# Stick-breaking prompt units: next scores ahead of the present values

### What is the reference?

```python
def stick_breaking(q, k, v, q_pos, k_pos):
    z = jnp.einsum('bqhd,bkhd->bhqk', q.astype(jnp.float32), k.astype(jnp.float32)) * (HEAD_DIM ** -0.5)
    mask = k_pos[None, :] < q_pos[:, None]
    log_1m = jnp.where(mask, jax.nn.log_sigmoid(-z), 0.0)
    tail = lax.cumsum(log_1m, axis=log_1m.ndim - 1, reverse=True) - log_1m
    a = jnp.where(mask, jnp.exp(jax.nn.log_sigmoid(z) + tail), 0.0)
    o = jnp.einsum('bhqk,bkhd->bqhd', a, v.astype(jnp.float32))
    return o.astype(v.dtype)
```

### What was edited?

TensorE makes the scores of unit u + 1 ahead of the values of unit u, waiting for each bank until ScalarE has read the weights of u from it. The mask of bank A is put behind the scores of bank B. The loop over i runs three times and the last two units are written out. ScalarE copies the output of a unit behind the first logarithm of the next one, and VectorE makes the output's low part behind the next unit's first sum.

```diff
@@ -694,7 +694,7 @@
                 act.wait_ge(vrows_out, n + 1)
                 nc.scalar.activation(vR[0:width(t), t, :], V_BANKS[n][0:width(t), :], ACT.Copy).then_inc(vrows_ready, 1)
 
-            def sb_logs(u, order, wid):
+            def sb_logs(u, order, wid, out=None):
 
                 for n, bank in enumerate(order):
                     cs = slice(BANK[bank], BANK[bank] + wid[bank])
@@ -702,6 +702,8 @@
                     nc.scalar.activation(sp[:, cs], sp[:, cs], ACT.Exp).then_inc(e_ready, 1)
                     if n:
                         ln(u, n - 1, order, wid)
+                    if n == 1 and out:
+                        out()
                     if isinstance(u, int) and u == 0 and n == 2:
                         take_v_rows(0)
                 ln(u, 2, order, wid)
@@ -760,11 +762,18 @@
                     gt = gate[:, (i % 2) * 4 + j, :]
                     nc.scalar.activation(gt, gt, ACT.Sigmoid).then_inc(gate_ready, 1)
 
+            def take_out(i, q):
+
+                act.wait_ge(sbo_out, i * 2 + (3 + q))
+                own = slice(q * HD, (q + 1) * HD)
+                nc.scalar.activation(ob_hi[own, i, 0:SEQ], att[0:HD, 3, :], ACT.Copy).then_inc(sbo_hi, 1)
+                nc.scalar.activation(ob_lo[own, i, 0:SEQ], att[HD:P, 3, :], ACT.Copy).then_inc(ob_low, 1)
+
             def sb_pair(i, with_gates=True, stage=True):
 
                 for q in range(2):
                     u = i * 2 + (2 + q)
-                    sb_logs(u, PROMPT_ORDER, PROMPT_W)
+                    sb_logs(u, PROMPT_ORDER, PROMPT_W, out=(lambda: take_out(i, 0)) if q else (lambda: take_out(i - 1, 1)) if with_gates else None)
                     if q or not with_gates:
                         round_next(i + 5, 2 * q)
                     else:
@@ -776,15 +785,11 @@
                     round_next(i + 5, 2 * q + 1)
                     if stage:
                         stage_high(i + 1, q)
-                    act.wait_ge(sbo_out, u + 1)
-                    own = slice(q * HD, (q + 1) * HD)
-                    nc.scalar.activation(ob_hi[own, i, 0:SEQ], att[0:HD, 3, :], ACT.Copy).then_inc(sbo_hi, 1)
-                    nc.scalar.activation(ob_lo[own, i, 0:SEQ], att[HD:P, 3, :], ACT.Copy).then_inc(ob_low, 1)
-
             sb_pair(0, with_gates=False)
             with act.Fori(1, 3) as i:
                 sb_pair(i)
             sb_pair(3, stage=False)
+            take_out(3, 1)
             sigmoids(3)
 
 
@@ -1153,11 +1158,13 @@
                 dve.wait_ge(sp_hi_ready, u * 3 + (n + 1))
                 nc.vector.tensor_tensor(sp_lo[:, cs], sp[:, cs], sp_hi[:, cs].bitcast(F32), ALU.subtract).then_inc(sp_split, 1)
 
-            def sb_sums(u, order, wid, adds):
+            def sb_sums(u, order, wid, adds, out=None):
 
                 added = 0
                 for n in range(3):
                     added = sb_add(u, n, order, wid, adds, added)
+                    if out and n == 0:
+                        out()
                     sb_split(u, n, order, wid)
 
             for u in range(2):
@@ -1221,9 +1228,7 @@
                     if w:
                         dve.wait_ge(a_split, 3 * w)
                     magnitudes(u, PROMPT_ORDER, PROMPT_W)
-                    if w:
-                        take_ob((w - 1) // 2, (w - 1) % 2)
-                    sb_sums(u, PROMPT_ORDER, PROMPT_W, PROMPT_ADDS)
+                    sb_sums(u, PROMPT_ORDER, PROMPT_W, PROMPT_ADDS, out=(lambda: take_ob((w - 1) // 2, (w - 1) % 2)) if w else None)
                     if q:
                         take_gate(i, 2)
                     else:
@@ -1859,46 +1864,62 @@
                 if u:
                     sample_values(u)
 
-            def prompt_scores(q):
+            def prompt_scores(q, free=None):
 
                 def qk(kb, out, q0, start=False, stop=False):
                     acc(out, k_st[q][:, kb * P:(kb + 1) * P], q_hi[q][:, q0:SEQ], start=start)
                     return acc(out, k_st[q][:, kb * P:(kb + 1) * P], q_lo[q][:, q0:SEQ], stop=stop)
 
+                def bank_free(n):
+
+                    if free is not None:
+                        pe.wait_ge(a_hi_ready, free + n)
+
                 strict = mask2[:, P:2 * P]
+                bank_free(1)
                 acc(att[:, 1, 0:P], ident_b[:], strict, start=True)
                 acc(att[:, 1, 256:384], ident_b[:], strict)
+                bank_free(2)
                 acc(att[:, 2, 0:P], ident_b[:], strict, start=True)
-                acc(att[:, 0, 0:P], ident_b[:], strict, start=True)
                 qk(2, att[:, 1, 0:256], 256)
                 qk(3, att[:, 1, 256:384], 384, stop=True).then_inc(z_out, 1)
+                bank_free(3)
+                acc(att[:, 0, 0:P], ident_b[:], strict, start=True)
                 qk(1, att[:, 2, 0:384], 128, stop=True).then_inc(z_out, 1)
                 qk(0, att[:, 0, :], 0, stop=True).then_inc(z_out, 1)
 
+            def prompt_unit(i, q, more=True):
+
+                u = i * 2 + (2 + q)
+                number = first_panel(i + 5) + 2 * q
+                panel(number, slot4(2 * q), 0, a_hi, a_lo)
+                panel(number + 1, slot4(2 * q + 1), 1, a_hi, a_lo, part=(0, 4))
+                tails(u, PROMPT_ORDER, prompt_tails,
+                      before_last=lambda: panel(number + 1, slot4(2 * q + 1), 1, a_hi, a_lo, part=(4, 6)))
+                panel(number + 1, slot4(2 * q + 1), 1, a_hi, a_lo, part=(6, KT))
+                if more:
+                    pe.wait_ge(kq_ready, i * 2 + (q + 2))
+                    prompt_scores(1 - q, free=i * 6 + 3 * q)
+                pe.wait_ge(sbo_taken, u)
+                pe.wait_ge(v_ready, i + 1)
+                for n, kbs in enumerate(((2, 3), (1,), (0,))):
+                    pe.wait_ge(a_split, i * 6 + (3 * q + n + 1))
+                    for kb in kbs:
+                        _, c, q0, w = PROMPT_KB[kb]
+                        v = v_st[:, kb, q].rearrange("p a n -> p (a n)")
+                        acc(att[:, 3, q0:SEQ], v, sp_hi[:, c:c + w], start=kb == 2)
+                        got = acc(att[:, 3, q0:SEQ], v, sp_lo[:, c:c + w], stop=kb == 0)
+                got.then_inc(sbo_out, 1)
+
             pe.wait_ge(tile_taken, 44)
-            with pe.Fori(0, 4) as i:
+            pe.wait_ge(kq_ready, 1)
+            pe.wait_ge(a_ready, 6)
+            prompt_scores(0)
+            with pe.Fori(0, 3) as i:
                 for q in range(2):
-                    u = i * 2 + (2 + q)
-                    pe.wait_ge(kq_ready, i * 2 + (q + 1))
-                    pe.wait_ge(a_ready, u * 3)
-                    prompt_scores(q)
-                    number = first_panel(i + 5) + 2 * q
-                    panel(number, slot4(2 * q), 0, a_hi, a_lo)
-                    panel(number + 1, slot4(2 * q + 1), 1, a_hi, a_lo, part=(0, 4))
-                    tails(u, PROMPT_ORDER, prompt_tails,
-                          before_last=lambda: panel(number + 1, slot4(2 * q + 1), 1, a_hi, a_lo, part=(4, 6)))
-                    panel(number + 1, slot4(2 * q + 1), 1, a_hi, a_lo, part=(6, KT))
-                    pe.wait_ge(sbo_taken, u)
-                    pe.wait_ge(v_ready, i + 1)
-
-                    for n, kbs in enumerate(((2, 3), (1,), (0,))):
-                        pe.wait_ge(a_split, i * 6 + (3 * q + n + 1))
-                        for kb in kbs:
-                            _, c, q0, w = PROMPT_KB[kb]
-                            v = v_st[:, kb, q].rearrange("p a n -> p (a n)")
-                            acc(att[:, 3, q0:SEQ], v, sp_hi[:, c:c + w], start=kb == 2)
-                            got = acc(att[:, 3, q0:SEQ], v, sp_lo[:, c:c + w], stop=kb == 0)
-                    got.then_inc(sbo_out, 1)
+                    prompt_unit(i, q)
+            prompt_unit(3, 0)
+            prompt_unit(3, 1, more=False)
 
             pe.wait_ge(sbo_taken, 8)
             for n in range(KT):
```

### What does the profiler show before the change?

How to read it: one execution, slowest core, us unless ns; L and a number is a source line. 1 busy time by engine, 2 the same in 40 slices (tenths; PEclk the granted TensorE clock), 3 DMA queues, 4 the chain that set the end, 5 groups by cost and what they waited for, 6 DMA issues and landing times.

```text
span 824.5 us, 15910 instructions
## 1 busy us (share of the span) xinstructions
PE 813.7 (99%) x6154; PEld 798.6 (97%) x6154; DVE 618.9 (75%) x1073; ACT 388.1 (47%) x668; POOL 295.2 (36%) x213
## 2 busy tenths in 40 slices
PE   9999999999999999999999999999999999999996
PEld 7999999999999999999999999999999999999995
DVE  4687876356879999876338988488966889488996
ACT  5657775244667758544342333233332333323532
POOL 2562222225545545344434300651035300552330
PEclk9999999999999999999999999999999999999999
DMA  9653112451112211143313113531134113412203
GB/s 285 240 165 99 52 52 66 153 166 52 53 53 87 65 51 51 51 169 125 103 55 100 52 52 104 153 102 53 51 107 147 51 51 102 147 57 78 75 2 115
DMA packets 68416, 78.16 MB, mean 95 GB/s; under 512 B 2536, under 2 KB 65040, under 8 KB 67984
## 3 DMA queue, kind: packets, MB, share of 16 engines
q1 hardware_dynamic: 68080, 76.92, 28.9%
q10 hardware_dynamic: 288, 0.60, 0.2%
HBM read 70.15 MB, written 8.93 MB: 96 GB/s over the span
## 4 chain that ended last, share of the span: by engine, by line
PE 91%; DVE 6%; issue 1%; ACT 1%; DMA 1%; DVEq 0%; SPq 0%; ACTq 0%
PE pan L1560 59%; PE pan L1775 12%; PE att L1775 11%; PE att L1713 1%; PE att L1686 1%; PE pan L1616 1%; PE att L1703 1%; PE att L1560 1%; DVE xT L1393 1%; DMA x_rows<-in_x_sample 1%; PE att L1855 1%; PE pan L1646 1%; DVE sq_sum L1492 0%; PE att L1742 0%; DVE x_out L1479 0%
## 5 line engine op out<-in xcount | busy, mean ns | idle before, releaser
L473 POOL TENSOR_TENSOR w_lo<-raw,w_hi 128x512 fp32r<-128x512 f32 x160 | 222.8, 1416 | 416.0 <-ACT w_hi L813 178.4
L1560 PE MATMUL pan<-a_hi,w_hi 128*128 128x288 f32 x624 | 134.0, 296 | 0.0
L1560 PE MATMUL pan<-a_lo,w_hi 128*128 128x288 f32 x624 | 133.4, 295 | 0.0
L1560 PE MATMUL pan<-a_hi,w_lo 128*128 128x288 f32 x624 | 132.8, 294 | 0.0
L1560 PE MATMUL pan<-h_lo,w_hi 128*128 128x288 f32 x512 | 109.5, 296 | 0.0
L1560 PE MATMUL pan<-h_hi,w_hi 128*128 128x288 f32 x512 | 109.4, 295 | 0.0
L1560 PE MATMUL pan<-h_hi,w_lo 128*128 128x288 f32 x512 | 108.8, 294 | 0.0
L1560 PEld LDWEIGHTS pan<-a_hi,w_hi 128*128 128x128 f32 x624 | 99.7, 188 | 1.0
L1560 PEld LDWEIGHTS pan<-a_hi,w_lo 128*128 128x128 f32 x624 | 100.0, 188 | 0.0
L1560 PEld LDWEIGHTS pan<-a_lo,w_hi 128*128 128x128 f32 x624 | 99.5, 188 | 0.0
L1775 PE MATMUL pan<-F_hi,w_hi 128*128 128x288 f32 x320 | 95.4, 298 | 0.6 <-DVE xT L1393 0.6
(11 more groups left out here) (279 smaller groups left out, 1750.5 us busy)
## 6 DMA issues: line engine op xcount, KB each, us to landing
raw<-in_w_in SPq DMA_DIRECT2D x34, 512.0 KB, 4.8
raw<-in_w_up SPq DMA_DIRECT2D x32, 512.0 KB, 4.5
raw<-in_w_down SPq DMA_DIRECT2D x32, 512.0 KB, 4.7
raw<-in_w_out SPq DMA_DIRECT2D x8, 512.0 KB, 4.1
x_spill<-xT SPq DMA_DIRECT2D x1, 2304.0 KB, 7.0
xT<-x_spill SPq DMA_DIRECT2D x1, 2304.0 KB, 10.4
x_rows<-in_x_prompt SPq DMA_DIRECT2D x4, 512.0 KB, 6.8
raw<-in_w_pa SPq DMA_DIRECT2D x4, 512.0 KB, 4.4
```

What stands on the lines that cost most here:

```text
L473: last = nc.gpsimd.tensor_tensor(w_lo[:, slot, k:k + 4, :], raw[:, rs, k:k + 4, j * P:(j + 1) * P], w_hi[:, slot, k:k + 4, :].bitcast(F32) ...
L1560: got = nc.tensor.matmul(out[:, h, 0:HALF], w, x[:, h * HALF:(h + 1) * HALF], start=first and n == 0, stop=last and n == 2)
```

### What were the times without the change?

| what | value |
|---|---|
| time, median of 3 runs | 827.5 us (826.42 to 828.25) |
| time of the profiled execution | 826.33 us |
| its span | 824.5 us |
| TensorE (PE) busy | 813.7 us, 99% |
| VectorE (DVE) busy | 618.9 us, 75% |
| ScalarE (ACT) busy | 388.1 us, 47% |
| GpSimd (POOL) busy | 295.2 us, 36% |
| prompt units | about 206 to 350 us of the span |

### Faster or slower?

Run time stayed within half a per cent, up by 0.21%.

The kernel became slower. The median is 828.7 us against 826.96 us for the kernel before, timed beside it on the same chip; the ratio is 1.0021, with a 95% interval of 1.0015 to 1.0027, or about 1.7 us. One of the 20 executions after, at 1324.85 us with a granted clock of 0.556, was in a slow state and is left out of the ratio (without it the median is 828.61 us). The profiled execution has a span of 826.4 us (824.5 before).

A forecast was written before the change was run, and what follows sets the result against it. The prediction took TensorE, busy for all 18.00 us of a unit, to set the pace. From 827.5 us it took 1.5 us (values) and 0.4 us (unit's border), giving 825.6 us, range 822.5 to 829.0.

The forecast's parts named there:

- That TensorE sets the pace: In the eight units of about 18 us, TensorE is busy all 18.00 us, VectorE 17.24; only gaps between matmuls can go.
- The gap at the values closes: Value matmuls' wait for VectorE's low part of the last weights closes in seven of eight units: 1.5 of 1.7 us.
- some of the gaps at the unit's border: Some of TensorE's shorter gaps at the unit's border may go too, allowed at 0.4 us.
- VectorE may idle for some 0.4 us in a unit: With the output work moved, VectorE may stand idle during ScalarE's first logarithm, some 0.4 us in a unit.
- most of it fits into a slack of 0.35 us: VectorE's last split ends at 290.51, TensorE wants it at 290.86; most of VectorE's delay fits into that 0.35 us.
- The strongest way to the other side: VectorE becomes the pace, its 0.4 us and a semaphore wait reaching TensorE in seven units: 830 us; slower by over 0.2%: 0.17.

### Why was the prediction wrong?

Main cause: moving VectorE's output work behind the next unit's first sum made VectorE's way to the last split of a unit longer by more than the slack that it had, so that VectorE held TensorE up in four of seven rounds, where it had done so in one. A round runs from one block of values and scores in TensorE's list to the next; a split is the low part for which TensorE waits ahead of the tails. Before, the output work filled the time in which ScalarE takes the first exponential and logarithm of the unit. Behind the first sum it no longer does: VectorE waits 0.41 us in the long unit that was compared, the operations behind the wait run at another time and take 0.57 us longer in sum, and the last split comes 0.98 us later (13.07 against 12.09 us from the first magnitude), where 0.35 us was free. TensorE's round there took 18.45 us against 17.76. With TensorE's new order kept and nothing else changed the kernel took 826.45 us; with that order and VectorE's output work alone moved, 829.41 us. With TensorE's order as before and the output moved on both engines it took 829.29 us, against 827.02 us for the kernel before.

Point by point:

- **That TensorE sets the pace, being busy for all of the unit.** This held for the kernel before in six of its seven rounds (17.76 to 17.86 us), but in one, of 18.87 us, TensorE already waited for VectorE. And it says nothing about the room on VectorE, which stood at 17.24 of 18.00 us in the same window.
- **The gap at the values closes, worth 1.5 us, and some of the gaps at the unit's border, 0.4 us.** The mechanism was right: the wait at the values fell from 1.7 to 0.2 us, and the 2.0 us at the border are gone. The worth was over-estimated. With TensorE's order alone the kernel was 0.12% faster (0.03 to 0.21%; 826.45 against 827.02 us), 0.6 us, or 1.0 us over the seven rounds of its trace, instead of 1.9. These gaps are idle time of the weight load, some 0.5 us in a round, and closing them shortened a round by 0.2 us, since matmuls already loaded went on meanwhile, as far as the profile shows: in the window that the prediction read they are busy for 18.00 of 18.00 us.
- **VectorE may idle for some 0.4 us in a unit.** Right for the last four units, 0.41 us each in the trace; in the three before them, where the scores come earlier against VectorE's work, it was 0.74 to 1.55 us.
- **That most of it fits into a slack of 0.35 us.** This is the step that failed, and it turned the sign. The delay was put at 0.4 us and taken to end there, but the stretch from the first magnitude to the last split grew by 0.98 us: 0.41 us of wait and 0.57 us of VectorE's work that took longer. That a mere shift lengthens this work is shown with 0.41 us of useless work put ahead of it and its order left alone: the same stretch grew by 0.78 us (that kernel took 829.72 us, of which about 1.3 us is a wait behind the last unit). And the slack was read from one unit: in the one before it the last split ended at 273.05 us and TensorE wanted it at 273.10, and in the one behind it TensorE already waited 0.78 and 0.17 us.
- **The strongest way to the other side: VectorE becomes the pace, 830 us.** That is what happened, at 828.7 us, since the closed gaps pay a part of it back. The measured time lies inside the stated range, but on the side of this rival: the forecast's own account, a gain, did not come about.

ScalarE's output copies put back its later logarithms, but VectorE waited for none of them: in the trace all its waits for a logarithm stand ahead of a unit's first sum. What stays open is whether the wait of 0.41 us would have cost anything without the longer work, and how much of the longer work follows from the wait and how much from the new order of VectorE's operations. A kernel with the output work cut in two, half of it ahead of the first sum, had nearly as much waiting in all (5.9 against 6.3 us for the first logarithm) and took 827.98 us against 827.47 for the kernel before, a difference not clear of noise. In the unit compared above it waited longer, 0.64 us, but its stretch was 12.35 us and its round no longer than before. So the wait alone does not settle the loss; the length of the whole stretch against the slack does.

### What carries over to other kernels?

An operation that looks misplaced, such as an output taken ahead of the sums that the next stage needs, may be what fills a round trip to another engine; before it is moved, look at what its engine would wait for in its place. Where two engines are both nearly full, as here at 100% and 96% of a unit, compare a delay on one with its slack to the other, read from every unit of the stage and not from one. And idle time of the weight load is not time of the matmuls: 0.5 us of it in a round was worth 0.2 us here.

### What did the runs show of the hardware?

Some of VectorE's operations with operands in SBUF took longer beside GpSimd's. In the kernel before, GpSimd's staging runs without a break from 282.89 to 287.32 us:

```profile
282.89 1.42 POOL L494 TENSOR_TENSOR q_lo<-qkvT,q_hi 64x512 fp32r<-64x512 f32 x1 [0.26 <-POOL w_lo L473]
284.37 1.51 POOL L495 TENSOR_TENSOR k_st<-qkvT,k_st 64x512 fp32r<-64x512 f32 x1
285.85 1.47 POOL L496 TENSOR_TENSOR q_lo<-qkvT,q_hi 64x512 fp32r<-64x512 f32 x1
```

VectorE in that time and just after:

```profile
283.20 1.53 DVE L1154 TENSOR_TENSOR sp_lo<-sp,sp_hi 128x384 fp32r<-128x384 f32 x1
284.65 0.55 DVE L1140 SCALAR_TENSOR_TENSOR sp<-att,sp 128x384 f32<-128x384 f32 x1
...
286.20 1.33 DVE L1152 CAST sp_hi<-sp 128x384 fp32r<-128x384 f32 x1
287.57 0.56 DVE L1154 TENSOR_TENSOR sp_lo<-sp,sp_hi 128x384 fp32r<-128x384 f32 x1
```

The same subtraction takes 1.53 us beside GpSimd and 0.56 us behind it; the sum that reads PSUM takes 0.55 us beside it. The cast took 1.33 us beside GpSimd; the same cast in the changed kernel, at 288.57 us and thus behind GpSimd's staging there, took 0.36 us. So how long VectorE's work is depends on when it starts: with 0.41 us of useless work put ahead, the stretch from the first magnitude to the last split went from 12.10 to 12.88 us, 0.37 us more than was put in.

Not every operation beside GpSimd was longer. The output's addition of before, at 280.78 us, took 0.69 us. It had started just ahead of GpSimd's operation, and that one took 1.76 us, where the four of its group (6.04 us) average 1.5:

```profile
280.87 1.76 POOL L473 TENSOR_TENSOR w_lo<-raw,w_hi 128x512 fp32r<-128x512 f32 x1
```

In the kernel with the output work cut in two (the subtraction ahead of the first sum, the addition behind it) the same happened: the addition started at 283.19 us and took 0.69, and GpSimd's first staging operation, started at 283.27, took 1.76 us instead of 1.42.

The Trainium skill, "SBUF — State Buffer", section "Who interferes with whom", says that a VectorE instruction with two SBUF inputs contends with a GpSimd instruction that reads SBUF. It says that one with at most one SBUF input, outside its two-port modes, does not contend; casts can enter those modes. The trace agrees in the three operations above (0.56 to 1.53 us, 0.55 us unchanged, 0.36 to 1.33 us). The page also says that issue order decides which of the two is blocked. The two additions that started ahead of GpSimd's operation and kept their 0.69 us agree with it, but no run here shows a single pair by itself.
